# Seven block products in place of eight for the gate and up products of two feed-forward layers, with the weight sums on GpSimd

### Which function is being tuned?

```python
D_MODEL, SEQ, D_FF = 1024, 512, 2816

def swiglu(x, w_gate, w_up, w_down):
    return (jax.nn.silu(x @ w_gate) * (x @ w_up)) @ w_down
...
        x = layer_norm(ALPHA * x + mix.astype(x.dtype), ln_mix_g[i], ln_mix_b[i])
        x = layer_norm(ALPHA * x + swiglu(x, w_ffn_gate[i], w_ffn_up[i], w_ffn_down[i]), ln_ffn_g[i], ln_ffn_b[i])
        gate = jax.nn.sigmoid(x @ w_ple_gate[i] + b_ple_gate[i])
        x = x + (p[i] @ w_ple[i]) * gate
```

### What was edited?

In each of the two layers, units 2 to 21 of the gate and up products leave the plain form. A unit is seen as a 2 by 2 block matrix (gate and up by the two halves of the 1024 input channels, each block 4 k-tiles of 128x128, a "quarter" of 512 columns), the input as a 2 by 2 block matrix too (two halves of the channels by two halves of the tokens). Seven block products, each 4 k-tiles by 3 matmuls of 256 columns, replace the eight in which 48 matmuls of 512 columns can be counted: 84 matmuls of 256 columns for a unit.

Four sums of input blocks are formed and cut once for a layer on VectorE and ScalarE. Four sums of weight blocks are formed for every unit: GpSimd makes two in one operation of 1024 columns and two in operations of 512 columns each. They are cut like weights, in two pairs of 1024 columns; of the unit itself three quarters, 1536 columns, are cut. The products end in four PSUM banks (256 columns of each are used), and VectorE adds them up in five operations before Silu and the product of the two. The raw slots of the ring fall from four to two in these units, since the sums take the room of the others. Two units in flight alternate between the two pairs of banks of psD and the four banks of psA.

```diff
+def quarters(first, second, columns):
+    return np.stack([rows(w, k0, 4, columns) for w, k0 in ((second, 0), (second, 4), (first, 0), (first, 4))], 1)
...
-                unit(("gu", layer, j), KT, 256, lambda a, j=j: np.concatenate(
-                    [rows(a["w_ffn_gate_2"][layer], 0, 8, cols(P * j, P * j + P)),
-                     rows(a["w_ffn_up_2"][layer], 0, 8, cols(P * j, P * j + P))], 2))
+                if j < PLAIN_GU:
+                    unit(("gu", layer, j), KT, 256, lambda a, j=j: np.concatenate(
+                        [rows(a["w_ffn_gate_2"][layer], 0, 8, cols(P * j, P * j + P)),
+                         rows(a["w_ffn_up_2"][layer], 0, 8, cols(P * j, P * j + P))], 2))
+                else:
+                    unit(("gu", layer, j), KT, 256, lambda a, j=j: quarters(
+                        a["w_ffn_gate_2"][layer], a["w_ffn_up_2"][layer], cols(P * j, P * j + P)))
...
+            ways = 2 if g[0] == "gu" or (g[0] == "down" and g[2] == 0) else 3 if g[0] in ("down", "ple_w") else 4
+            at = min(range(ways), key=lambda i: last[i])
...
+        SUM_P = [v.rearrange("p a t -> p (a t)") for v in parts(12288, 16384, 8)]
+        HID_P = parts(20480, 26624, HS)
+        SUMS = [flat(21504 + 1024 * i, 1024) for i in range(4)]
+        SGT = [flat(25600 + 512 * i, 512) for i in range(2)]
+        TH = [flat(31744 + 512 * i, 512) for i in range(2)]
+        CB = [area(lo, 4)[:, :, 256:512] for lo in (4096, 8192)]
...
+        def fast_banks(s):
+            if s % 2 == 1:
+                return psA[:, 0:2, :], psA[:, 2:4, :]
+            n = GROUP_NO[("gu", layer_of(s), 1)] % 2
+            return psD[:, 1 - n, :, :], psD[:, n, :, :]
...
+            def weight_sums(s):
+                if s % N_FAST == 0:
+                    pool.wait_ge(sem("w_lo"), SPLIT_NO[FAST[s] - 1] + 1)
+                else:
+                    pool.wait_ge(sem("pair_lo"), 2 * s - 1)
+                loaded(pool, FAST[s])
+                pool.tensor_tensor(block_pair(S13), block_pair(raw_quarters(s, 1, 2)),
+                                   raw_quarters(s, 0).unsqueeze(1).to_broadcast([P, 2, QUARTER]), ALU.add)\
+                    .then_inc(sem("w_sums"), 1)
+                if s % N_FAST > 0:
+                    pool.wait_ge(sem("pair_lo"), 2 * s)
+                pool.wait_ge(sem("w_sums"), 2 * s + 1)
+                step(pool.tensor_tensor(S24[:, 0:QUARTER], S13[:, 0:QUARTER], raw_quarters(s, 2), ALU.add))
+                pool.tensor_tensor(S24[:, QUARTER:2 * QUARTER], S24[:, 0:QUARTER], raw_quarters(s, 3), ALU.add)\
+                    .then_inc(sem("w_sums"), 1)
...
+                def pair_hi(s, which):
+                    if s % N_FAST == 0:
+                        act.wait_ge(sem("units_done"), FAST[s])
+                    elif which == 0:
+                        fast_done(act, s - 1, 3)
+                    else:
+                        half_done(act, s - 1)
+                    act.wait_ge(sem("w_sums"), 2 * s + which + 1)
+                    act.activation((G13, G24)[which][0], (S13, S24)[which], ACT.Copy).then_inc(sem("pair_hi"), 1)
+                def silu(s):
+                    act.wait_ge(sem("fast_moved"), 4 * s + 4)
+                    cb = CB[s % 2]
+                    act.activation(cb[:, 2, :], fast_banks(s)[0][:, 0, 0:256], ACT.Silu)
+                    act.activation(cb[:, 3, :], cb[:, 3, :], ACT.Silu).then_inc(sem("fast_silu"), 1)
+                def first_copy(s):
+                    fast_done(act, s, 1)
+                    if s % N_FAST >= 2:
+                        act.wait_ge(sem("hidden"), FT * layer + tile_no(s) - 1)
+                    act.activation(CB[s % 2][:, 2, :], fast_banks(s)[0][:, 0, 0:256], ACT.Copy)\
+                       .then_inc(sem("first_copy"), 1)
...
+                    for s in run:
+                        if s > run[0]:
+                            pair_hi(s, 1)
+                            silu(s - 1)
+                        first_copy(s)
+                        ahead(FAST[s] + 1)
+                        if s > run[0]:
+                            hidden_hi(s - 1)
+                        if s < run[-1]:
+                            pair_hi(s + 1, 0)
...
+                def input_sums():
+                    xq = [[X[:, 4 * k:4 * k + 4, 256 * t:256 * t + 256] for t in range(2)] for k in range(2)]
+                    t1, t2, t3, t4 = (v.rearrange("p (k t) -> p k t", k=4) for v in SUMS)
+                    dve.wait_ge(sem("ln_x"), KT * (2 * layer + 1))
+                    dve.tensor_tensor(t1, xq[0][0], xq[0][1], ALU.subtract).then_inc(sem("x_sums"), 1)
+                    dve.wait_ge(sem("x_sums"), 4 * layer + 1)
+                    dve.scalar_tensor_tensor(t2, t1, -1.0, xq[1][1], ALU.mult, ALU.subtract).then_inc(sem("x_sums"), 1)
+                    dve.tensor_tensor(t3, xq[1][1], xq[0][1], ALU.subtract).then_inc(sem("x_sums"), 1)
+                    dve.wait_ge(sem("x_sums"), 4 * layer + 2)
+                    dve.scalar_tensor_tensor(t4, t2, -1.0, xq[1][0], ALU.mult, ALU.subtract).then_inc(sem("x_sums"), 1)
+                    for i in range(4):
+                        part_hi_ready(dve, ("sum", layer), i)
+                        cs = slice(1024 * i, 1024 * i + 1024)
+                        dve.tensor_tensor(SUM_P[1][:, cs], SUMS[i], SUM_P[0][:, cs], ALU.subtract)\
+                           .then_inc(sem("x_lo"), 1)
...
+                def pair_lo(s, which):
+                    dve.wait_ge(sem("pair_hi"), 2 * s + which + 1)
+                    hi, lo_ = (G13, G24)[which]
+                    dve.tensor_tensor(lo_, (S13, S24)[which], hi, ALU.subtract).then_inc(sem("pair_lo"), 1)
+                def early_sums(s):
+                    cb, (ab, dc) = CB[s % 2], fast_banks(s)
+                    fast_done(dve, s, 2)
+                    dve.wait_ge(sem("first_copy"), s + 1)
+                    dve.tensor_tensor(cb[:, 1, :], dc[:, 1, 0:256], cb[:, 2, :], ALU.add).then_inc(sem("fast_moved"), 1)
+                    fast_done(dve, s, 3)
+                    dve.wait_ge(sem("fast_moved"), 4 * s + 1)
+                    dve.tensor_tensor(cb[:, 1, :], dc[:, 0, 0:256], cb[:, 1, :], ALU.add).then_inc(sem("fast_moved"), 1)
+                def middle_sums(s):
+                    cb, (ab, dc) = CB[s % 2], fast_banks(s)
+                    fast_done(dve, s, 4)
+                    dve.wait_ge(sem("fast_moved"), 4 * s + 2)
+                    dve.tensor_tensor(cb[:, 1:3, :], cb[:, 1:3, :], ab[:, 1:2, 0:256].to_broadcast([P, 2, 256]),
+                                      ALU.add).then_inc(sem("fast_moved"), 1)
+                def last_sums(s):
+                    cb, (ab, dc) = CB[s % 2], fast_banks(s)
+                    half_done(dve, s)
+                    dve.wait_ge(sem("fast_moved"), 4 * s + 3)
+                    dve.tensor_tensor(cb[:, 0:4:3, :], dc[:, :, 0:256], cb[:, 2:3, :].to_broadcast([P, 2, 256]),
+                                      ALU.add).then_inc(sem("fast_moved"), 1)
+                def hidden(s):
+                    cb = CB[s % 2]
+                    dve.wait_ge(sem("fast_silu"), s + 1)
+                    dve.scalar_tensor_tensor(cb[:, 0:2, :], cb[:, 0:2, :], -1.0, cb[:, 2:4, :], ALU.mult, ALU.mult)\
+                       .then_inc(sem("hidden"), 1)
+                def hidden_lo(s):
+                    j = tile_no(s)
+                    part_hi_ready(dve, ("hid", layer), j)
+                    hi, lo_ = (v[:, j % HS, :].rearrange("p (a t) -> p a t", a=2) for v in HID_P)
+                    dve.tensor_tensor(lo_, CB[s % 2][:, 0:2, :], hi, ALU.subtract).then_inc(sem("x_lo"), 1)
...
+                    for s in run:
+                        if s > run[0]:
+                            last_sums(s - 1)
+                            pair_lo(s, 1)
+                            hidden(s - 1)
+                        early_sums(s)
+                        ahead(FAST[s] + 1)
+                        if s > run[0]:
+                            hidden_lo(s - 1)
+                        if s < run[-1]:
+                            pair_lo(s + 1, 0)
+                        middle_sums(s)
...
+                def fast(bank_, w, i, x, start):
+                    for k in range(4):
+                        ws = [v[:, QUARTER * i + P * k:QUARTER * i + P * k + P] for v in w]
+                        xs = [v(k) for v in x]
+                        for n, (a, b) in enumerate(((1, 0), (0, 1), (0, 0))):
+                            mm = pe.matmul(bank_[:, 0:256], ws[a], xs[b], start=start and k == 0 and n == 0,
+                                           stop=k == 3 and n == 2, skip_group_check=not start)
+                    return mm
...
+                own = parts_of(FAST[s], KT, 256)
+                first = s - run[0] < 2
+                if not first:
+                    pe.wait_ge(sem("fast_moved"), 4 * (s - 2) + 4)
+                    pe.wait_ge(sem("fast_silu"), s - 1)
```

(207 more changed lines are left out.)

33 lines of the change are left out of this document (18 added, 15 removed).

### What does the profiler show before the change?

How to read it: one execution, slowest core, us unless ns; L and a number is a source line. 1 busy time by engine, 2 the same in 40 slices (tenths; PEclk the granted TensorE clock), 3 DMA queues, 4 the chain that set the end, 5 groups by cost and what they waited for, 6 DMA issues and landing times.

```text
span 2621.1 us, 29230 instructions
## 1 busy us (share of the span) xinstructions
PE 2516.9 (96%) x12112; PEld 1961.0 (75%) x12112; DVE 1464.8 (56%) x1543; ACT 1131.0 (43%) x1285; POOL 149.3 (6%) x165
## 2 busy tenths in 40 slices
PE   7998996999999999999999999999989999999998
PEld 4677883888888886877757768888768667888876
DVE  3685545888888886545675343333363744323344
ACT  3423223787777776322354242222252734222223
POOL 1001011110101100000000100000100010000010
PEclk9898997999999999999999999999999999999999
DMA  7123213999999996322202222232312012232220
GB/s 272 56 99 133 101 47 154 345 363 370 359 361 358 361 358 251 154 86 83 90 2 79 97 73 83 94 105 73 113 65 101 29 55 82 77 109 97 74 95 33
DMA packets 64565, 388.74 MB, mean 148 GB/s; under 512 B 13360, under 2 KB 13488, under 8 KB 22576
## 3 DMA queue, kind: packets, MB, share of 16 engines
q1 hardware_dynamic: 53712, 373.20, 38.9%
q0 software_dynamic: 9280, 8.42, 0.9%
q10 hardware_dynamic: 1440, 5.24, 0.5%
HBM read 391.00 MB, written 20.97 MB: 157 GB/s over the span
## 4 chain that ended last, share of the span: by engine, by line
PE 87%; DVE 5%; ACT 3%; DMA 3%; issue 1%; POOL 0%; SPq 0%; ACTq 0%; DVEq 0%; POOLq 0%
PE psD L2877 72%; PE psD L2885 1%; PE psA L2050 1%; DMA ring<-w_dense 1%; DMA ring<-w_moe 1%; PE psA L1097 1%; DVE ring_r L2502 1%; PE psA L2950 1%; ACT ring_r L2286 1%; PE psA L3080 1%; PE psA L1973 1%; PE psA L3140 1%; PE psD L2100 1%; PE psA L2088 1%; PE psA L2930 1%
## 5 line engine op out<-in xcount | busy, mean ns | idle before, releaser
L2877 PE MATMUL psD<-rounded,ring_r 128*128 128x512 f32 (+1 forms) x6168 | 1456.4, 397 | 15.7 <-DVE ring_r L2502 12.3
L2877 PEld LDWEIGHTS psD<-rounded,ring_r 128*128 128x128 f32 (+1 forms) x6168 | 1155.2, 188 | 315.3 <-issue 24.0
L2502 DVE TENSOR_TENSOR ring_r<-ring,ring_r 128x2048 fp32r<-128x2048 f32 (+3 forms) x143 | 307.1, 2147 | 232.5 <-ACT ring_r L2286 228.8
L2877 PE MATMUL psD<-ring_r,rounded 128*128 128x512 f32 (+1 forms) x1728 | 412.6, 395 | 5.7 <-DVE rounded L983 2.4
L2286 ACT ACTIVATE ring_r<-ring 128x2048 fp32r<-128x2048 f32 (+3 forms) x143 | 251.9, 1762 | 366.0 <-PE psD L2877 359.5
L2877 PEld LDWEIGHTS psD<-ring_r,rounded 128*128 128x128 f32 x1728 | 320.0, 191 | 86.4 <-issue 8.7
L978 DVE TENSOR_TENSOR ring_r<-ring,ring_r 128x2048 fp32r<-128x2048 f32 x128 | 293.2, 2291 | 44.4 <-ACT ring_r L776 42.3
L776 ACT ACTIVATE ring_r<-ring 128x2048 fp32r<-128x2048 f32 x128 | 245.2, 1917 | 58.0 <-DMA ring<-w_moe 33.4
L2877 PE MATMUL psD<-rounded,rounded 128*128 128x512 f32 x768 | 192.1, 399 | 0.0
L1828 DVE TENSOR_TENSOR arena<-arena,psD 128x512 f32<-128x512 f32 x44 | 30.2, 687 | 255.3 <-ACT arena L1523 255.3
L2877 PEld LDWEIGHTS psD<-rounded,rounded 128*128 128x128 f32 x768 | 139.8, 189 | 27.6 <-issue 0.2
(11 more groups left out here) (433 smaller groups left out, 2027.5 us busy)
## 6 DMA issues: line engine op xcount, KB each, us to landing
ring<-w_moe SPq DMA_DIRECT2D x192, 1024.0 KB, 7.3
ring<-w_dense SPq DMA_DIRECT2D x134, 1024.0 KB, 4.8
ring<-w_dense SPq DMA_DIRECT2D x16, 768.0 KB, 4.1
ring<-w_dense SPq DMA_DIRECT2D x16, 640.0 KB, 3.9
arena<-x_t SPq DMA_DIRECT2D x1, 2048.0 KB, 7.9
token_rows<-arena ACTq DMA_DIRECT2D x4, 512.0 KB, 2.6
arena<-pair_rows SPq DMA_DIRECT2D x4, 512.0 KB, 7.8
arena<-pair_rows ACTq DMA_DIRECT2D x4, 512.0 KB, 8.3
```

Source lines behind the costliest of these rows:

```text
L2502: dve.tensor_tensor(lo_, ring_of(u, nk, nco), hi, ALU.subtract).then_inc(sem("w_lo"), 1)
L2877: mm = pe.matmul(out, w[a], x[b], start=start and i == 0, stop=stop_ and i == 2)
```

### What were the times without the change?

| | |
|---|---|
| time, median of 3 | 2624.71 us |
| span of the profiled execution | 2621.1 us |
| PE busy | 2516.9 us (96%) |
| PE weight loads busy | 1961.0 us (75%) |
| DVE (VectorE) busy | 1464.8 us (56%) |
| ACT (ScalarE) busy | 1131.0 us (43%) |
| POOL (GpSimd) busy | 149.3 us (6%) |
| PE's share of the chain that ended last | 87% (72% on the dense products' line, L2877) |

### What happened to the run time?

Run time went down by 1.5%.

The changed kernel takes 2586.16 us (median of 4 runs, 2583.48 to 2589.71) beside 2624.72 us for the kernel before: a ratio of 0.985, with a 95% interval of 0.9835 to 0.9864. It is 38.6 us faster; 2630 us was forecast.

A forecast was written before the change was run, and what follows sets the result against it. TensorE bounds the kernel before; after the change VectorE and GpSimd were to set the pace at 11.1 us. 2624.7 us less 4 of steady gain plus 10 for input sums gave about 2630 us, range 2596 to 2665 us.

The forecast's parts named there:

- TensorE's side of the sum: Gate and up products: 84 matmuls at 0.120 us cost 10.1 us against 11.2, removing 45 us over 40 units.
- Who sets the pace, the step that failed: Changed gate and up units: VectorE and GpSimd, sharing one path, set a pace of 11.1 us.
- a steady gain of 4 us: Changed gate and up units: the gain shrinks to 0.1 us for each of 40 units, 4 us.
- What was right in it: Changed units: VectorE's operations with two SBUF inputs and GpSimd's additions do not run side by side.
- Why the size was off: Shared path per changed unit: VectorE's 5.6 us plus GpSimd's 5.2 us make 10.8 us, 11.1 us with gaps.
- the forecast limit: Changed units: the path shared by VectorE and GpSimd carries 10.8 us and limits the pace to 11.1 us.
- The fixed price: Start of each layer: input sums ahead of the first changed unit's cuts idle TensorE about 5 us, 10 us in both.

### Why was the prediction wrong?

The change made the kernel 38.6 us faster, 2586.2 us against 2624.7, because TensorE still sets the pace in the gate and up products and has an eighth less to do: a unit takes 9.80 us where it took 11.2. With the eighth block product put back, and all sums and cuts kept, the unit took 11.20 us again and the kernel 2641.1 us, beside 2624.3 us for the kernel before in the same rounds. So the matmuls that were removed are worth 54.9 us, and everything that was added costs 16.8 us, each to a few us. The forecast was 2630 us, slower, and the measured time lies below its range of 2596 to 2665 us.

- **TensorE's side of the sum.** The forecast took 0.120 us for a matmul of 256 columns, from the one stretch of that width in the kernel before, and so 10.1 us for a unit and 45 us in all. The direction was right and the size low: the fast units ran at 0.1167 us (9.80 / 84), half of the 0.2335 us of 512 columns, in layer 0's second half at 0.1178. About half of the difference is a way of reading: 0.120 is the length of that stretch, 11.52 us, over its 96 matmuls, and that length holds 0.16 us beyond the pace. From start to start it is 0.1183. The measured worth is 54.9 us.
- **Who sets the pace, the step that failed.** The forecast let VectorE and GpSimd set it at 11.1 us, with a steady gain of 4 us. TensorE did, at 9.80, and had no wait in any fast unit behind the first of a run. With one of GpSimd's additions shortened from 512 columns to 64, VectorE's busy time in 78.5 us fell from 68.35 to 57.59 us and the kernel did not get faster (2587.4 us).
- **What was right in it.** VectorE's operations with two SBUF inputs and GpSimd's additions do take turns, and those that read PSUM run beside them. The trace after shows it to 0.1 us: a VectorE operation of 0.69 us took 1.78 behind a GpSimd addition, while a PSUM sum beside one kept its 0.69. The Trainium skill, "SBUF — State Buffer", section "SBUF: two separate sides", states it as an exclusive lock held for a whole instruction by whichever starts first; this trace agrees (1.78 us in place of 0.69).
- **Why the size was off.** The forecast added whole durations, 5.6 us of VectorE's operations with two SBUF inputs and 5.2 us of GpSimd's additions, 10.8 us, and then 0.3 us for gaps. The trace after shows the eight operations, undisturbed, at 10.5 us (one addition of 1024 columns takes 2.41 us, not twice 1.29), and overlaps in place of gaps: most begin about 0.1 us before the one ahead ends. From end to end the queue is 9.72 us long. A tenth of a microsecond in each term turned a limit just under TensorE's 9.80 into one above it.
- **How near it was.** With one more addition of 512 columns on GpSimd the pace went to 10.87 us, TensorE waited about 0.5 us in each unit, and the kernel took 2618.4 us. So the forecast limit is real; the shared path takes 9.72 us, which is 0.1 us less than TensorE's 9.80 and not 1.3 us more.
- **The fixed price.** The forecast put 10 us on the input sums, which hold TensorE up ahead of the first fast unit of each layer, about 5 us in each. The place was right and the idle time nearly so: TensorE waited 4.06 us in layer 0 and 3.36 + 1.14 us in layer 1, and with three of the four input sums left out 2.04 + 1.12 and 1.07 + 1.49 us. The total was low, 10 us where everything added cost 16.8, because the forecast put nothing on TensorE's clock behind a wait. The granted clock fell to its lower level there, and the two starts cost 7.1 and 7.4 us, 3 us of each by the clock. With the eighth product back they cost 5.8 and 4.9 us behind the same waits, so 16.8 us is a few us low for the changed kernel. The trace of the kernel before had such a stretch too: behind a wait of 4.00 us the mean granted clock of the next 3.6 us was 0.55. The second down product of layer 1, which was not in the forecast, came 1.93 us late and took 1.6 us longer than that of layer 0, at a mean clock of 0.53 in its first 3.6 us.

What stays open is why a unit takes 9.89 us and not 9.80 in some halves of a layer. It is not the shared path: with the addition shortened both halves of layer 0 ran at 9.89 us, and TensorE has no wait there. Open too is what decides whether the clock falls. With waits of 3.36 and 1.14 us in layer 1 it fell in the changed kernel, with 3.35 and 1.19 us in the same place it did not when the eighth product was back. The length of the wait alone does not tell.

### What carries over to other kernels?

When the work that one engine sheds goes to others, compare their queue with the new pace of the first, and build that queue from starts and not from durations: here eight undisturbed records of 0.7 to 2.4 us add up to 10.5 us for a path of 9.72. With the addition of 1024 columns priced as two of 512 and 0.3 us put in for gaps that became 11.1 us, and the difference decided the sign. Count as one queue only VectorE's operations with two SBUF inputs and GpSimd's, and let PSUM reads fall beside them, as the 0.68 and 0.69 us of the sums did here. Take a pace from start to start too: the length of a run over its count gave 0.120 us here for 0.1183. And price a start-up wait with what TensorE's clock does behind it: a wait of 4.06 us cost 7.1 us, and one of 4.07 us, with one more addition on GpSimd, 5.7.

### What did the runs show of the hardware that was not expected?

- f32r matmuls of 256 columns, each with its own weights, ran at 0.1167 us without a gap for 88 us, with their weight loads busy throughout (78.50 of 78.50 us). 96 of them have a length of 11.36 us; the run of 96 elsewhere in both kernels has 11.52.
- Filling the shared path to 9.72 of 9.80 us gave TensorE no wait in any of the fast units past the first of a run.
- On a TensorE that had been busy at 2.4 GHz, the granted clock fell behind waits of 4.06 us, of 3.36 and 1.14 us, of 2.04 and 1.12 us, and of 1.93 us alone. It did not behind 3.35 and 1.19 us, 1.07 and 1.49 us, or 1.66 us (the last with one more addition on GpSimd, ahead of the same down product). Behind nearly the same wait, 4.06 and 4.07 us in layer 0, the first unit of 84 matmuls took 12.99 us in one kernel and 11.59 in another.
